# The q path and V moved into the Hyena input stage, scores two pairs ahead, and one pass for the sums of squares

**Profile.** The page is one execution under the profiler, slowest core; times in us unless marked ns, Lnnn a source line. Parts: engine busy times, 40 slices in busy tenths (PEclk is TensorE's granted clock), DMA queues, the critical chain, the costliest instruction groups (busy, mean ns, idle before and its releaser), DMA issues.

```text
span 585.2 us, 7772 instructions; the slowest of 8 cores (573.9 to 585.2 us)
## 1 busy us (share of the span) xinstructions
PE 475.8 (81%) x2731; PEld 302.9 (52%) x2731; DVE 280.6 (48%) x590; ACT 160.5 (27%) x251; POOL 167.8 (29%) x241
## 2 busy tenths in 40 slices
PE   0667978997999677788878875989999995599994
PEld 0635656785588333254766434366768672133331
DVE  0636688117254734541598893158374584300102
ACT  1614532144343336331655202011111010210110
POOL 0000019880000078400746782643150600000000
PEclk9997997998999877988799996698999998979998
DMA  8963555921740040913125895264999299999992
GB/s 227 340 217 136 181 169 182 163 72 37 228 150 6 2 157 1 313 46 120 45 55 163 257 318 191 72 217 134 312 334 343 107 296 270 352 325 340 326 381 75
DMA packets 39155, 112.01 MB, mean 191 GB/s; under 512 B 2313, under 2 KB 13321, under 8 KB 35788
## 3 DMA queue, kind: packets, MB, share of 16 engines
q1 hardware_dynamic: 35168, 102.64, 54.1%
q10 hardware_dynamic: 3948, 8.86, 6.3%
HBM read 109.66 MB, written 0.26 MB: 188 GB/s over the span
## 4 chain that ended last, share of the span: by engine, by line
PE 52%; DVE 21%; DMA 10%; ACT 7%; issue 5%; POOLq 2%; POOL 2%; DVEq 1%; ACTq 1%; SPq 0%
PE PS L552 13%; PE PS L895 6%; PE PS L545 5%; PE PS L546 4%; DMA plain<-in_ada_w 4%; PE PS L547 4%; DMA plain<-in_ffn_w_down 3%; DMA s5t<-in_s_in 2%; DVE sz L1620 2%; PE PS L609 2%; DVE PS L1620 2%; PE PS L820 1%; PE PS L854 1%; PE PS L1019 1%; PE PS L1077 1%
## 5 line engine op out<-in xcount | busy, mean ns | idle before, releaser
L552 PE MATMUL PS<-late_plain,mT 128*64 128x512 f32 (+1 forms) x184 | 40.0, 595 | 0.9 <-ACTq L1568 0.8
L545 PE MATMUL PS<-h_hi,whi 128*128 128x512 f32 x80 | 32.7, 409 | 2.5 <-DVE wlo L1623 2.5
L546 PE MATMUL PS<-h_lo,whi 128*128 128x512 f32 x80 | 32.0, 400 | 0.0
L547 PE MATMUL PS<-h_hi,wlo 128*128 128x512 f32 x80 | 31.9, 398 | 0.0
L1623 DVE TENSOR_TENSOR wlo<-raw,whi 128x1024 fp32r<-128x1024 f32 (+1 forms) x14 | 16.4, 1171 | 31.8 <-ACT whi L1195 31.1
L895 PE MATMUL PS<-tw,fw 128*128 128x256 f32 x128 | 30.0, 385 | 1.7 <-POOLq L2339 1.6
L895 PE MATMUL PS<-vtok,fw 128*128 128x256 f32 x128 | 30.3, 387 | 0.0
L2334 POOL TENSOR_TENSOR sd<-tw 128x512 f32<-128x512 f32 x8 | 10.2, 1269 | 67.8 <-DVEq L2063 67.6
L609 PE MATMUL PS<-ones,sqc 128*128 128x1 f32 x56 | 12.2, 352 | 20.0 <-DVE sqc L1620 20.0
L895 PEld LDWEIGHTS PS<-tw,fw 128*128 128x128 f32 x128 | 23.7, 190 | 7.9 <-POOLq L2339 3.6
L1620 DVE TENSOR_TENSOR tw<-PS,plain 128x512 f32<-128x512 f32 x16 | 11.1, 692 | 33.9 <-PE PS L1022 33.2
(11 more groups left out here) (373 smaller groups left out, 1082.4 us busy)
## 6 DMA issues: line engine op xcount, KB each, us to landing
plain<-in_ada_w SPq DMA_DIRECT2D x16, 1024.0 KB, 14.3
plain<-in_w_in SPq DMA_DIRECT2D x15, 1024.0 KB, 9.8
late_plain<-in_ffn_w_gu SPq DMA_DIRECT2D x13, 1024.0 KB, 20.2
plain<-in_ada_first SPq DMA_DIRECT2D x8, 1024.0 KB, 21.0
late_plain<-in_ffn_w_down SPq DMA_DIRECT2D x8, 1024.0 KB, 23.6
raw<-in_w_in SPq DMA_DIRECT2D x12, 512.0 KB, 5.9
late_plain<-in_ffn_w_gu SPq DMA_DIRECT2D x6, 768.0 KB, 19.4
plain<-in_window SPq DMA_DIRECT2D x4, 1024.0 KB, 9.3
```

What stands on the lines that cost most here:

```text
L545: pe.matmul(o, w[0], x[0], start=first, stop=False)
L546: pe.matmul(o, w[0], x[1], start=False, stop=False)
L547: return pe.matmul(o, w[1], x[0], start=False, stop=last)
L552: ins = pe.matmul(PS[half(hf), 512 * b:512 * b + n], x, w[hf], start=first, stop=last)
```

**Timings so far.**

| | before |
|---|---|
| runs (us) | 586.93, 601.42, 606.0; median 601.42 |
| the profiled execution (us) | 587.09 |
| its span, slowest of 8 cores (us) | 585.2 |
| the spans of the 8 cores (us) | 573.9 to 585.2 |
| TensorE busy | 475.8 us (81%) |
| VectorE, ScalarE, GpSimd busy | 280.6, 160.5, 167.8 us |
| share of the chain of waits | PE 52%, DVE 21%, DMA 10%, ACT 7%, issue 5% |
| bytes moved | 112.01 MB, mean 191 GB/s |

**Task.**

```python
hx = modulate(rmsnorm(x, norm_mix[i]), mx[:, 0], mx[:, 1])   # mx: silu(c) @ ada_w + ada_b
hc = modulate(rmsnorm(ctx, norm_mix[i]), mc[0], mc[1])
zx = hx @ w_in[i]
zc = hc @ w_in[i][:, :OFF_HY]
k_x, v_x = mla_keys_values(zx, mla_kv_norm[i], mla_w_ukv[i], rope)
q_x = mla_queries(zx, mla_q_norm[i], mla_w_uq[i], rope)      # norm of a 256 wide latent, product, rotation
a_x = blocked_attend(q_x, concat([k_c, k_x]), concat([v_c, v_x]))   # 8 heads, 768 keys
s_x = s5_glu(s5_mixer(zx[..., OFF_S5:OFF_HY], ...), s5_w_glu[i])
e_x = hyena_mixer(zx[..., OFF_HY:OFF_GATE], hyena_filters(...), ...)  # filters: two sin layers and a product
x = x + mx[:, 2] * merge_branches(zx, (a_x, s_x, e_x), branches, w_out[i])
x = x + mx[:, 5] * swiglu(modulate(rmsnorm(x, norm_ffn[i]), mx[:, 3], mx[:, 4]), ffn_w_gu[i], ffn_w_down[i])
```

**Modification.** Start: VectorE adds the squares of all eight channel tiles into one tile, so the ones product on TensorE runs once over 7 token tiles where it ran four times; the S5 input is loaded in two transfers, its first three groups of columns ahead of the constants; squaring stands before the two silu activations; the modulation columns are computed two blocks ahead of the block that uses them; the wide S5 angle reductions move into the first two blocks. Hyena stage: the query latent goes to n = 5, the two filter layers from n = 6, 7 to n = 5, 6, the query transposes, rows and all of V to n = 7, the turned queries to just before the barrier; a third buffer (`kvsq`) serves the short convolution of n = 1. Attention stage: keys of two pairs, then scores of two pairs, are issued ahead; the S5 output transposes are cut in two; the gate product follows them; the second gate's halves go to pairs 2 and 3. GpSimd begins its S5 work after the last normalised block. The core of the diff:

```diff
+        cqs = r("cqs", [TO, QL])
+        qnT = r("qnT", [P, 2, TO])
+        qF = r("qF", [P, NPAIR, QK])
+        qr = [r(f"qr{i}", [P, NPAIR, ROPE // 2]) for i in range(3)]
+        qT = Region(merged_at, merged_at + 2 * K)("qT", [QK, NPAIR, P])
+        vf = [tmp[2], kvsq[:, 0:T]] + 3 * [tmp[2], gates[:, 1, :]]
...
-            pe.wait_ge(ld["small"], 16)
-            open_(0, "xx")
-            for i in range(KD // 2):
-                pe.wait_ge(s["sqa"], i + 1)
-                for t in range(KT + 1):
-                    t0 = t * P if t < KT else TA - P
-                    ins = pe.matmul(bank(0, 1, (KT + 1) * i + t), sqc[i % 3][:, 0, t0:t0 + P], ones[:, 0:1],
-                                    start=True, stop=True)
-                close(ins, "ss", ("xx", i))
...
+            pe.wait_ge(s["silu"], 2)
+            open_(0, "xx")
+            pe.wait_ge(s["sqa"], KD // 2)
+            for t in range(KT + 1):
+                t0 = t * P if t < KT else TA - P
+                ins = pe.matmul(bank(0, 1, t), sqc[0][:, 0, t0:t0 + P], ones[:, 0:1], start=True, stop=True)
+            close(ins, "ss", "xx")
+            mod_columns(0)
+            mod_columns(1)
+            mod_turned(0)
+            mod_turned(1)
+
+            pe.wait_ge(s["dg"], 1)
+            open_(4, "R")
+            open_(5, "R1")
+            pe.matmul(bank(4), ones[:, :], dg[:, 0:T], start=True, stop=True)
+            close(pe.matmul(bank(5, TA - T), ones[:, :], dg[:, T:TA], start=True, stop=True), "ss", "R")
 
...
+            for k in range(KD):
+                if k + 2 < KD:
+                    mod_columns(k + 2)
+                if k % 2 == 0:
+                    c, w = split_chunk()
+                s5_in(k, 0, 3, w)
+                if k + 2 < KD:
+                    mod_turned(k + 2)
+                ins = s5_in(k, 3, KT, w)
+                if k % 2 and k < KD - 1:
+                    close(ins, "s5in", ("split", c))
...
+            def q_latent():
+                c, w = plain_chunk()
+                open_(3, "cq")
+                for k in range(KD):
+                    ins = pe.matmul(bank(3, QL)[0:TO], ho[:, k, 1:TO + 1], w[:, k, :], start=(k == 0), stop=(k == KD - 1))
+                close(ins, "q", "cq")
+                ends["plain", c] = ends["cq"]
+
+            def q_normed():
+                pe.wait_ge(s["qn"], 1)
+                open_(4, "qnT")
+                for k in range(2):
+                    ins = pe.transpose(bank(4, TO, k * TO), cqs[:, k * P:(k + 1) * P], ident[0:TO, 0:TO])
+                close(ins, "q", "qnT")
+
+            def q_rows():
+                c, w = plain_chunk()
+                pe.wait_ge(s["qnT"], 2)
+                open_(5, "qF")
+                for k in range(2):
+                    wq = w[:, k, :].rearrange("k (p two d) -> k p two d", two=2, d=QK)
+                    ins = folded(5, NPAIR * QK, qnT[:, k, :], (wq[:, :, 0, :], wq[:, :, 1, :]), k == 0, k == 1)
+                close(ins, "q", "qF")
+                ends["plain", c] = ends["qF"]
+
+            def q_turned():
+                pe.wait_ge(s["qrot"], 1)
+                open_(4, "qT")
+                for p in range(NPAIR):
+                    ins = pe.transpose(bank(4, P, p * P)[0:QK], qF[:, p, :], ident)
+                close(ins, "q", "qT")
+
+            def values(t0, t1):
+                pe.wait_ge(ld["ukv"], 16)
+                for t in range(t0, t1):
+                    b = 2 + t % 2
+                    open_(b, ("v", t))
+                    close(pe.matmul(bank(b), kvT[:, t * P:(t + 1) * P],
+                                    ukv[:, :].rearrange("k (h c) -> k h c", h=HEADS)[:, :, NOPE:], start=True, stop=True),
+                          "att", ("v", t))
...
+                if n == 5:
+                    q_latent()
+                if n == 7:
+                    q_normed()
                 to_tokens(n - 1)
                 if n in (3, 4):
                     chunk_order(8 * (n - 3), 8 * (n - 2))
-                if n >= 6:
-                    filter_layer(n - 6)
+                if n in (5, 6):
+                    filter_layer(n - 5)
+                if n == 7:
+                    values(0, 3)
+                    q_rows()
+                    values(3, KT)
             to_tokens(7)
+            q_turned()
             phase_end(1)
...
-            pe.wait_ge(s["qn"], 1)
-            open_(0, "qnT")
-            for k in range(2):
-                ins = pe.transpose(bank(0, TO, k * TO), cqs[:, k * P:(k + 1) * P], ident[0:TO, 0:TO])
-            close(ins, "q", "qnT")
             keys(0)
-            c, w = plain_chunk()
-            pe.wait_ge(s["qnT"], 2)
-            open_(6, "qF")
-            for k in range(2):
-                wq = w[:, k, :].rearrange("k (p two d) -> k p two d", two=2, d=QK)
-                ins = folded(6, NPAIR * QK, qnT[:, k, :], (wq[:, :, 0, :], wq[:, :, 1, :]), k == 0, k == 1)
-            close(ins, "q", "qF")
-            ends["plain", c] = ends["qF"]
-
-            gate(2, 4)
-            pe.wait_ge(s["qrot"], 1)
-            open_(7, "qT")
-            for p in range(NPAIR):
-                ins = pe.transpose(bank(7, P, p * P)[0:QK], qF[:, p, :], ident)
-            close(ins, "q", "qT")
+            keys(1)
+            s5_outputs(0)
             pe.wait_ge(s["qT"], 1)
             pe.wait_ge(s["krT"], 4)
             def second_gate(i):
@@ -856,22 +870,20 @@
                 ends["g2"] = ends["plain", c]
 
             scores(0)
+            scores(1)
+            s5_outputs(1)
+            gate(2, 1)
             for p in range(NPAIR):
-                if p + 1 < NPAIR:
-                    keys(p + 1)
-                if p == 3:
-                    second_gate(1)
-
+                if p >= 2:
+                    second_gate(p - 2)
                 pe.wait_ge(s["prob"], p + 1)
                 for b, t0, t1 in ((6, 0, 4), (7, 4, KT)):
                     open_(b, ("pT", p, b))
                     for t in range(t0, t1):
                         ins = pe.transpose(bank(b, P, (t - t0) * P), prob[p % 2][:, t * P:(t + 1) * P], ident)
                     close(ins, "att", ("pT", p, b))
-                if p + 1 < NPAIR:
-                    scores(p + 1)
-                if p == 2:
-                    second_gate(0)
+                if p + 2 < NPAIR:
+                    keys(p + 2)
 
                 wait(pe, taken["pT", p, 6])
                 wait(pe, taken["pT", p, 7])
@@ -883,6 +895,8 @@
                         ins = pe.matmul(PS[half(j), 512 * 7:512 * 7 + TO], V[:, t, 2 * p + j, :], pT[p % 2][:, t, half(j)],
                                         start=(t == 0), stop=(t == KT - 1))
                 close(ins, "att", ("o", p))
+                if p + 2 < NPAIR:
+                    scores(p + 2)
...
+            load(s5t[:, NPD * 9:NPD * 12], a["s5_in"][:, 0:NPD * 3], "s5")
             load(cst[:, :], a["cst"], "small")
-            load(s5t[:, NPD * 9:], a["s5_in"], "s5")
+            load(s5t[:, NPD * 12:], a["s5_in"][:, NPD * 3:], "s5b")
+            act.wait_ge(ld["s5"], 16)
+            after().activation(R(2), R(2), ACT.Exp).then_inc(s["s5c"], 1)
+
+            for i in range(KD // 2):
+                act.wait_ge(ld[f"part{i}"], 16)
+                if i >= 3:
+                    act.wait_ge(s["sqa"], 2)
+                after().activation(sqc[i % 3][:, :, :], xc[:, 2 * i:2 * i + 2, :], ACT.Square).then_inc(s["sq"], 1)
...
+            def columns_out(kb):
+                wait(act, ends["plain", kb])
+                copy(acol[kb % 2], bank(6 + kb % 2, 2 * P)).then_inc(s["acol"], 1)
+
             act.wait_ge(s["var"], 1)
             after().activation(rs[:, 0, 2, 0:KT + 1], rs[:, 0, 1, 0:KT + 1], ACT.Sqrt).then_inc(s["sqrt"], 1)
+            columns_out(0)
+            columns_out(1)
             load(sel[:, :, :], a["sel"], "sel")
+            split_to(0)
+            wait(act, ends["R"])
+            copy(rbc, bank(4, TA)).then_inc(bank_free[4], 1)
+            wait(act, taken["R"])
+            act.drain().then_inc(s["rbc"], 1)
+            act.nop().then_inc(bank_free[5], 1)
 
             for kb in range(KD):
-                wait(act, ends["plain", kb])
...
+            def values_out(t0, t1):
+                for t in range(t0, t1):
+                    wait(act, ends["v", t])
+                    copy(V[:, t, :, :].rearrange("p h v -> p (h v)"), bank(2 + t % 2)).then_inc(bank_free[2 + t % 2], 1)
+                    wait(act, taken["v", t])
+                    act.drain().then_inc(s["V"], 1)
...
+                if n == 5:
+                    wait(act, ends["cq"])
+                    link(after().activation(cqs[:, :], bank(3, QL)[0:TO], ACT.Square, accum_out=rs[0:TO, 1, 0, 0:1]))
+                    act.drain().then_inc(s["cq"], 1)
...
+                if n in (5, 6):
+                    act.wait_ge(s["hya"], n - 4)
+                    after().activation((hid1, hrnd)[n - 5][:, :], harg[:, :], ACT.Sin).then_inc(s["hid"], 1)
```

(171 more changed lines are left out.)

88 lines of the change are left out of this document (11 added, 77 removed).

**Effect.** Change in run time: -1.1%.

The changed kernel runs at 0.9885 of the time before (95% interval 0.9858 to 0.9913), 6.8 us less by that ratio on 587 us; its lowest run took 579.56 us. The forecast was minus 23 us. Both medians mix in executions in which one half of the chip ran at a lower clock (590.18 us before, 592.5 us after, 20 runs each); the ratio leaves these out.

What follows compares the result with a forecast made beforehand. The prediction took a serial chain to bound the start, with TensorE full in the Hyena stage but partly idle around the barrier; 587 - 7 (start) - 16 (Hyena and attention) = 564 us, range 550 to 582 us.

Steps and rivals of the forecast that it cites:

- the Hyena and attention part: Hyena and attention stages: minus 19 us of idle time, less 3 us for new stalls, so minus 16 us.
- The start: Kernel start: fewer ones products and a shorter S5 wait, less costs on VectorE and angle work; net about minus 7 us.
- Later stages move along whole.: Later stages: they depend on TensorE's progress, so they should move along whole; no separate size given.
- it costs its full-clock time in the Hyena stage and leaves the same work behind it.: Work moved into the full Hyena stage: not free, costs its full-clock time there and leaves the same work behind it.
- What goes is idle time: Hyena and attention stages: idle time goes, with a faster query latent 14 us, plus 5 estimated; minus 19 us.
- new stalls: Hyena blocks n = 5 to 7: VectorE, already busy 8.39 of 15 us, gets both chains; 3 us given back.
- three counted waits: TensorE idle before the query latent (4.96 us), the first keys (3.35) and the first transposes (3.36), claimed to go.
- The other side, 605 us.: VectorE and ScalarE delay each Hyena block some 5 us, GpSimd the S5 tables; about 605 us; slower by over 2%: 0.04.

**Why the prediction missed.**

The direction was right, the size was not: minus 23 us was forecast and about minus 7 came. By the ratio that is 580 us, still near the upper end of the 550 to 582 us stated, but the gain is 1.15%, where over 2% had been given a chance of 0.86. The main cause is that the Hyena and attention part, forecast at minus 16 us, gave 1.7 us: from the fourth Hyena transposes to the last product of the attention stage the kernel takes 103.5 us, for 105.2 before (medians over the cores; 103.4 for 103.7 by the means). TensorE met new waits behind the in-order queues of ScalarE and VectorE, and ran at the lower clock behind some of them. With only the order of three steps in these queues and the place of one transfer changed, the same stretch took 98.5 us. So some 5 of the 14 us that are missing there are shown by a run to be such waits; the rest is read from the traces.

- **The start, forecast at minus 7 us.** The ones products fell from 9.13 to 3.15 us, nearly as forecast (6.0 for 6.8 us). The first S5 product came 5.4 us earlier, held by the tokens' transfer, which lands at 20.1 us and had not been priced. The forecast took 2 us back for angle work in the first blocks; instead the eight blocks became 4.0 us shorter, and the turned S5 input came 9.1 us earlier (99.8 for 108.9 us). That is 2 us more than forecast.
- **Later stages move along whole.** This step failed for the start's gain. GpSimd's table work starts 4.7 us later than before (89.6 for 84.9 us) while TensorE is 9 us further, so it now lies beside VectorE's work on the key factors. The six writes of `kdg` took 0.65 us each in the median, up to 1.32, where they had taken 0.28, and TensorE waited 5.2 us for 0.6. From the turned S5 input to the second Hyena transposes the kernel takes 47.2 us for 43.6 before, although the earlier split of a weight part alone saves 3.2 us there (40.4 us with the start left as it was). With the last part of GpSimd's work there left out the stretch took 39.8 us. Starting GpSimd early instead gave 39.8 us as well, but 6.4 us more in the input blocks. What came through of the start, with the earlier split, is 5.2 us at the second transposes (147.2 for 152.4).
- **"... it costs its full-clock time in the Hyena stage and leaves the same work behind it."** This held only in part. The query latent took 3.67 us, near the 3.5 forecast. But V took 7.21 us (4.22 + 2.99) where it had taken 5.83, since its first half ran at a granted clock of 0.66. From the fourth transposes to the end of the attention stage TensorE's busy time grew from 84.9 to 86.8 us on the profiled cores, where the forecast had let it fall by 2.3.
- **"What goes is idle time", minus 19 us, and "new stalls", plus 3.** This is the step that failed. By it TensorE's idle time in this part had to fall by 13.7 us (11.7 in three counted waits and 5 estimated, less 3). It fell by 3.1, from 20.3 to 17.2 us on the profiled cores. The three waits counted, 4.96, 3.35 and 3.36 us, did vanish from their places, but what caused them did not all go with them. The 3.35 us before the first keys were taken for a wait of the query path, since the copy of the turned query latent ended it. That copy stood in VectorE's queue behind the rotation of the keys. The rotation stayed (4.4 us on VectorE after the swap product), VectorE's copy of the first pair's keys now stands behind it, and TensorE waits 3.59 us for that one. ScalarE's four copies of the rotated keys, 0.9 us each, had run while TensorE computed the first keys, with the query rows and the gate product still ahead of the scores; with these two gone from there, TensorE waits 2.41 us for the copies before the first scores. In the Hyena stage the filter's sine and the norm's root, each with a table load of 1.28 us, now stand in ScalarE's queue ahead of the split of the next weight part, and TensorE waits 2.65 us and then runs 15 products in 6.4 us at half clock, where 15 at 0.228 us are 3.4: 3.0 us more. V waits 2.18 us for its weights. The new waits in the Hyena stage alone, with the half clock, are thus 7.8 us, where 3 had been set aside; and the 5 us for an overlap of the rotation and for shorter waits between pairs came from no trace.
- **The other side, 605 us.** Its mechanism, ScalarE and VectorE holding up Hyena blocks and GpSimd's later start, was in the main the right one; only the size was small, 2.65 us before one block and not 5 before each, and GpSimd's start hurt VectorE's speed. That it held up the S5 tables does not show: the last stretch took the same time within 0.6 us.

VectorE's queue around that wait, before the change (core 4; start, length, what; idle before in brackets). TensorE stands from 223.5 to 226.87 us, until the copies of `qnT`:

```profile
222.40 1.72 DVE L1620 TENSOR_TENSOR krA<-krA,krope 32x768 f32<-32x768 f32 x1
224.15 1.91 DVE L1620 TENSOR_TENSOR krs<-krs,krA 32x768 f32<-32x768 f32 x1
226.15 0.66 DVE L1863 TENSOR_SCALAR qnT<-PS,cst 128x64 f32<-128x64 f32 x2
```

and after it (core 3), where TensorE stands until 222.38 us:

```profile
218.40 1.41 DVE L1650 TENSOR_TENSOR krA<-krA,krope 32x768 f32<-32x768 f32 x1
219.85 1.70 DVE L1650 TENSOR_TENSOR krs<-krs,krA 32x768 f32<-32x768 f32 x1
221.63 1.22 DVE L1925 COPY kT<-PS 64x512 f32<-64x512 f32 x2
```

ScalarE's part of the wait before the first scores, from the timeline after the change (start, length, what):

```profile
218.47 1.05 ACT L1216 ACTIVATE kT<-PS 64x512 f32<-64x512 f32 x2 [2.75 <-PE PS L840]
223.77 0.59 ACT L1216 ACTIVATE kT<-PS 64x512 f32<-64x512 f32 x1 [4.25 <-PE PS L840]
...
225.07 3.61 ACT L1216 ACTIVATE kT<-krs 32x768 f32<-32x768 f32 x4
```

The rotated keys were ready at 221.6 us, but their copies stood in the queue behind those of the second pair (223.77), which waited for TensorE, which waited for VectorE. With the copies put first, together with the other two steps and the transfer above, the way from the eighth Hyena transposes to the first scores took 2.0 us less. How much of the remaining idle time could go by further ordering was not tried.

The Trainium skill, "ScalarE: Activation LUTs", section "What ACT_TABLE_LOAD costs", gives about 1283 ns for a table load whatever the set; this trace agrees, with 1.28 us for each.

**What to carry to other kernels.**

Before work is moved off a stretch, ask which chain of other engines ran under it; the idle time that a trace shows beside the work is only what was left uncovered, and more of the chain shows when the cover goes. The instruction that ends a wait need not be its cause: look at what stood ahead of it in its engine's queue, and whether that stays. Where a stage is full of work and fed by in-order queues, put each step that waits for a long chain behind the steps that feed the next product, and look again after each move, since here about half of the waits taken out came back at the next ones. When one part of a kernel moves earlier, check which engine did not move with it and beside what it now runs.

**What the runs showed of the hardware.**

- Beside GpSimd a VectorE instruction took over four times as long. With GpSimd in products of 1.06 to 1.29 us, `tensor_scalar` of 128x128 took up to 1.32 us; with GpSimd's products left out it took 0.28. The Trainium skill, "SBUF — State Buffer", section "Who interferes with whom", says that the two share a pair of ports, and that when VectorE is in a mode that uses both of its ports, which `tensor_scalar` can enter, whoever issues first holds the pair for its whole instruction while the other blocks fully. The longest write, 1.32 us, is near one GpSimd product of 1.06 us on top of 0.28 us, which agrees.
- The same kernel differs from one set of executions to the next: the kernel before, 590.18 us (median), took 620.16 and 608.43 us on two chips later. In one execution on the first of these, cores had clocks of 0.84 beside 0.94. In the profiled executions there the work behind the attention stage took 327 to 334 us, for 306 in the main comparison. Stretches between the first S5 product and the end of the attention stage mostly agreed within 0.5 us where the code was the same.
- After 2.65 us without products TensorE was at 1.2 GHz for 6.4 us (granted clock 0.52, 0.427 us from product to product), and then at 2.4 GHz (1.00, 0.228 us).
